# Two RMSNorms and a gate's constants, reordered in a hybrid two-layer trunk

**Profiler page.** The page is one execution under the profiler, slowest core; times in us unless marked ns, Lnnn a source line. Parts: engine busy times, 40 slices in busy tenths (PEclk is TensorE's granted clock), DMA queues, the critical chain, the costliest instruction groups (busy, mean ns, idle before and its releaser), DMA issues.

```text
span 1908.2 us, 34441 instructions
## 1 busy us (share of the span) xinstructions
PE 1812.4 (95%) x13336; PEld 1687.7 (88%) x13336; DVE 1527.5 (80%) x1864; ACT 1177.6 (62%) x1412; POOL 44.5 (2%) x37
## 2 busy tenths in 40 slices
PE   7999989989998999989998999999999999999997
PEld 7999979989998999979988889988888888988885
DVE  6986576855556887576769989899999989999996
ACT  4644356434444644446457776687878878887884
POOL 0011000000000010100000000000000000000000
PEclk9999989989999999989999999999999999999999
DMA  7536334455543545434568999899999999999995
GB/s 258 169 124 191 111 111 155 155 221 192 182 152 111 166 144 168 141 105 132 178 256 314 373 373 357 334 391 383 420 410 413 396 410 394 411 421 394 411 408 208
DMA packets 104902, 507.70 MB, mean 266 GB/s; under 512 B 16080, under 2 KB 32720, under 8 KB 57552
## 3 DMA queue, kind: packets, MB, share of 16 engines
q1 hardware_dynamic: 97392, 502.54, 69.1%
q10 hardware_dynamic: 7392, 3.54, 0.7%
HBM read 502.63 MB, written 3.41 MB: 265 GB/s over the span
## 4 chain that ended last, share of the span: by engine, by line
PE 34%; DVE 13%; issue 5%; ACT 0%; DVEq 0%; POOLq 0%; POOL 0%; ACTq 0%
PE banks_all L2145 17%; DVE wm_lo L2481 9%; PE banks_all L2190 6%; PE banks_all L2160 3%; PE banks_all L2175 2%; PE banks_all L2095 1%; PE banks_all L817 1%; PE banks_all L563 1%; PE banks_all L2118 1%; PE banks_all L798 1%; DVE w_lo L1167 1%; DVE acts L2493 1%; DVE work_c L1510 0%; DVE hm L2510 0%; DVE work_c L1512 0%
## 5 line engine op out<-in xcount | busy, mean ns | idle before, releaser
L2481 DVE TENSOR_TENSOR wm_lo<-ring,wm_hi 128x2048 fp32r<-128x2048 f32 x322 | 729.3, 2285 | 5.0 <-ACT wm_hi L2255 4.9
L2255 ACT ACTIVATE wm_hi<-ring 128x2048 fp32r<-128x2048 f32 x322 | 604.7, 1910 | 11.7 <-DMA ring<-moe_units 9.0
L1167 DVE TENSOR_TENSOR w_lo<-raw,w_hi 128x1024 fp32r<-128x1024 f32 x208 | 258.9, 1254 | 125.0 <-ACT w_hi L855 124.4
L2145 PE MATMUL banks_all<-wm_hi,xm 128*128 128x256 f32 x2016 | 291.0, 290 | 19.4 <-DVE xm L2450 18.9
L2145 PEld LDWEIGHTS banks_all<-wm_hi,xm 128*128 128x128 f32 x2016 | 267.1, 194 | 40.6 <-ACT wm_hi L2255 16.4
L855 ACT ACTIVATE w_hi<-raw 128x1024 fp32r<-128x1024 f32 x208 | 217.5, 1052 | 104.8 <-PE banks_all L798 35.3
L2145 PE MATMUL banks_all<-wm_lo,xm 128*128 128x256 f32 x1792 | 257.8, 287 | 9.7 <-DVE wm_lo L2481 9.5
L2145 PEld LDWEIGHTS banks_all<-wm_lo,xm 128*128 128x128 f32 x1792 | 234.5, 195 | 14.2 <-DVE wm_lo L2481 13.4
L563 PE MATMUL banks_all<-x_hi,w_hi 128*128 128x256 f32 x1088 | 162.3, 293 | 0.3 <-ACT x_hi L425 0.3
L563 PE MATMUL banks_all<-x_lo,w_hi 128*128 128x256 f32 x1088 | 155.1, 286 | 0.9 <-DVE x_lo L433 0.9
L563 PE MATMUL banks_all<-x_hi,w_lo 128*128 128x256 f32 x1088 | 153.5, 284 | 0.0
(11 more groups left out here) (380 smaller groups left out, 2335.9 us busy)
## 6 DMA issues: line engine op xcount, KB each, us to landing
ring<-moe_units SPq DMA_DIRECT2D x336, 1024.0 KB, 8.3
raw<-mix_units SPq DMA_DIRECT2D x208, 512.0 KB, 3.9
work_c<-dense_units SPq DMA_DIRECT2D x16, 1024.0 KB, 4.8
raw<-dense_units SPq DMA_DIRECT2D x12, 1024.0 KB, 4.8
dcv<-dense_units SPq DMA_DIRECT2D x5, 1024.0 KB, 4.7
h<-x SPq DMA_DIRECT2D x2, 512.0 KB, 4.1
gates<-cdiag SPq DMA_DIRECT2D x2, 512.0 KB, 7.9
flat_u<-work_e ACTq DMA_DIRECT2D x2, 512.0 KB
```

The costliest lines, as they stand in the source:

```text
L1167: o.run(dve.tensor_tensor(w_lo[pair_of(u)][cut], raw[u % MIX_SLOTS][cut], w_hi[pair_of(u)][cut].bitcast(F32), ALU.subtract), S["unit_lo"])
L2145: last = pe.matmul(out, x_st[a][:, k, :], w[b][:, k, :], start=(j == 0 and k == 0), stop=(j == len(products) - 1 and k == KD - 1))
L2255: act.activation(pair_at(p, place)[0], slot_at(place), ACT.Copy).then_inc(S["unit_hi"], 1)
L2481: dve.tensor_tensor(b, slot_at(place), a.bitcast(F32), ALU.subtract).then_inc(S["unit_lo"], 1)
```

**Starting point.**

| | us |
|---|---|
| median of 3 runs (1909.9 to 1910.44) | 1909.93 |
| the profiled execution's own time | 1910.36 |
| its span in the profile | 1908.2 |
| TensorE matmul busy | 1812.4 (95%) |
| VectorE busy | 1527.5 (80%) |
| ScalarE busy | 1177.6 (62%) |

**Task.**

```python
def rmsnorm(x, g, eps=EPS):
    xf = x.astype(jnp.float32)
    y = xf * lax.rsqrt(jnp.mean(xf * xf, axis=-1, keepdims=True) + eps)
    return (y * g.astype(jnp.float32)).astype(x.dtype)

    h = x
    for l in range(DEPTH):
        xn = rmsnorm(h, norm_mix[l])
        (aq, ak, av, bq, bk, bv, cx, cg, dq, dk, dv, dz, dbeta, da) = split_in_proj(xn @ w_in[l])
        ...
        o_c = rglru_mixer(cx, cg, c_conv_w[l], c_conv_b[l], c_w_a[l], c_b_a[l], c_w_x[l], c_b_x[l],
                          c_lambda[l])
        ...
        h = h + jnp.sum(gates * y_br, axis=2) @ w_out[l]
        xn = rmsnorm(h, norm_ffn[l])
        if l % 2 == 0:
            h = h + swiglu(xn, ffn_w1[l // 2], ffn_w3[l // 2], ffn_w2[l // 2])
        else:
            h = h + moe_swiglu(xn, router[l // 2], moe_w1[l // 2], moe_w3[l // 2], moe_w2[l // 2])
    return rmsnorm(h, norm_final)
```

**Change tried.** The transposes take h itself, without its row factor. The copy out of PSUM applies the channel gain. The row factor reaches all partitions as a row: VectorE makes a diagonal matrix of it (identity times factor), TensorE multiplies it by a matrix of ones, and VectorE multiplies the gained copy by the result. For the dense norm the squares are taken by column blocks, each once its quarter of the output projection has been added to h, and a small reduction adds the four sums. The low part of the first weight unit (`split_lo(0)`) stands behind the norm's split in all three places. Lambda's constants move from step 3 to step 8, behind the convolution's four taps (steps 4 to 7). The constant ones is loaded with the first piece of constants.

```diff
--- before.py
+++ after.py
@@ -142,7 +142,7 @@
         for i, step in enumerate(steps):
             at_half.setdefault(half + i, []).append(step)

-    put(3, ("lambdas", 0))
+    put(8, ("lambdas", 0))
     put(4, *[("c_conv", tap) for tap in range(TAPS)])
     put(9, ("c_gates", 0), ("c_gelu_arg", 0), ("c_gelu_arg", 1), ("c_gated", 0))
     put(12, ("c_gelu_tanh", 0), *[("c_decay", m) for m in range(NB)])
@@ -237,9 +237,9 @@
         def in_gates(b0, b1):
             return gates[:, b0:b1, :].rearrange("p k t -> p (k t)")

-        xs = in_gates(0, 8).rearrange("p (a d) -> p a d", a=TT)
+        diag = in_gates(0, 1).rearrange("p (t s) -> p t s", t=TT)
         xraw = gates[:, 8:16, :]
-        squares = in_gates(8, 12)
+        squares = in_gates(4, 8)
         cgate = gates[:, 16:20, :]
         cdg = in_gates(20, 24).rearrange("p (g c) -> p g c", g=8)
         cpad = in_gates(24, 29)[:, 0:NB * (SEQ + 3)].rearrange("p (b t) -> p b t", b=NB)
@@ -392,30 +392,51 @@
             pool.wait_ge(S["sumsq_ready"], TT)
             pool_rsqrt(pool, o, TT, 1.0, 1e-6, S["rstd_ready"])

-        def norm_pe(pe, S, xs):
-            pe.wait_ge(S["xs_ready"], TT)
-            for q in range(2):
-                for t in range(TT):
+        def norm_pe(pe, S, diag, arrives):
+
+            for t in range(TT):
+                arrives(t)
+                for q in range(2):
                     for k in range(4):
                         last = pe.transpose(psum[2 + 2 * q + t][:, k * P:(k + 1) * P],
-                                            xs[:, t, (4 * q + k) * P:(4 * q + k + 1) * P], ident)
+                                            h[:, t, (4 * q + k) * P:(4 * q + k + 1) * P], ident)
                     last.then_inc(S["xT_psum"], 1)
-
-        def norm_dve(dve, o, S, xs, xraw, gain, meanwhile=lambda: None):
-
-            dve.wait_ge(S["rstd_ready"], 1)
             for t in range(TT):
-                o.run(dve.tensor_scalar(xs[:, t, :], h[:, t, :], rstd[:, t:t + 1], None, ALU.mult),
-                      S["xs_ready"])
-            meanwhile()
-            for q in range(2):
-                for t in range(TT):
-                    dve.wait_ge(S["xT_psum"], 2 * q + t + 1)
+                pe.wait_ge(S["xs_ready"], t + 1)
+                pe.matmul(psum[6 + t][:, 0:P], ones, diag[:, t, :], start=True, stop=True
+                          ).then_inc(S["xT_psum"], 1)
+
+        def norm_dve(dve, o, S, diag, xraw, gain, sums=lambda: None):
+
+            for t in range(TT):
+                if t == 1:
+                    sums()
+                for q in range(2):
+                    dve.wait_ge(S["xT_psum"], 2 * t + q + 1)
                     o.run(dve.tensor_tensor(
                         xraw[:, 4 * q:4 * q + 4, t * P:(t + 1) * P],
                         psum[2 + 2 * q + t][:, :].rearrange("p (k s) -> p k s", k=4),
-                        gain[:, 4 * q:4 * q + 4].unsqueeze(2).to_broadcast([P, 4, P]), ALU.mult),
+                        gain[:, 4 * q:4 * q + 4].unsqueeze(2).to_broadcast([P, 4, P]), ALU.mult))
+            dve.wait_ge(S["rstd_ready"], 1)
+            for t in range(TT):
+                o.run(dve.tensor_scalar(diag[:, t, :], ident, rstd[:, t:t + 1], None, ALU.mult), S["xs_ready"])
+            o.settle()
+            for q in range(2):
+                for t in range(TT):
+                    dve.wait_ge(S["xT_psum"], 2 * TT + t + 1)
+                    cut = (slice(None), slice(4 * q, 4 * q + 4), slice(t * P, (t + 1) * P))
+                    o.run(dve.tensor_tensor(
+                        xraw[cut], xraw[cut],
+                        psum[6 + t][:, 0:P].unsqueeze(1).to_broadcast([P, 4, P]), ALU.mult),
                         S["xraw_ready"])
+
+        def column_squares(act, b):
+
+            act.wait_ge(S_MIX["f_out_taken"], b + 1)
+            for t in range(TT):
+                act.activation(gates[:, 2 * KD + TT * b + t, :],
+                               h[:, t, b * UC:(b + 1) * UC], ACT.Square, scale=DM ** -0.5,
+                               accum_out=ss[:, 4 * t + b:4 * t + b + 1]).then_inc(S_FFN["sumsq_ready"], 1)

         def norm_split_act(act, o, S):
             for q in range(2):
@@ -513,13 +534,13 @@
                     sp.dma_start(par[:, :], params[layer, :, :]).then_inc(S["small_loaded"], 16)
                     load_cdg()
                 else:
-                    sp.dma_start(con[:, 0:C_ONES], consts[:, 0:C_ONES]).then_inc(G["ident_loaded"], 16)
+                    sp.dma_start(con[:, 0:C_TRI], consts[:, 0:C_TRI]).then_inc(G["ident_loaded"], 16)
                     sp.dma_start(con[:, C_IOTA:C_COLS], consts[:, C_IOTA:C_COLS]).then_inc(G["ident_loaded"], 16)
                     sp.dma_start(par[:, :], params[layer, :, :]).then_inc(S["small_loaded"], 16)
                     load_unit(0)
                     load_unit(1)
                     load_cdg()
-                    sp.dma_start(con[:, C_ONES:C_IOTA], consts[:, C_ONES:C_IOTA]).then_inc(G["con_loaded"], 16)
+                    sp.dma_start(con[:, C_TRI:C_IOTA], consts[:, C_TRI:C_IOTA]).then_inc(G["con_loaded"], 16)
                 for u in range(0 if layer else 2, MIX_UNITS):
                     if not layer and u == 4:
                         sp.wait_ge(S["solved"], 1)
@@ -831,9 +852,10 @@
                     if layer:
                         pe.wait_ge(G["mixer_cleared"], 1)
                         pe.sem_inc(G["begun_again"], 1)
+                        norm_pe(pe, S, diag, lambda t: pe.wait_ge(S_FFN["h_ready"], 2 * t + 2))
                     else:
                         pe.wait_ge(G["ident_loaded"], 32)
-                    norm_pe(pe, S, xs)
+                        norm_pe(pe, S, diag, lambda t: pe.wait_ge(G[f"h_loaded{t}"], 16))
                     if layer:
                         pe.sem_inc(G["dense_left"], 1)

@@ -875,8 +897,11 @@
                     else:
                         norm_act(act, o, S, squares, lambda t: act.wait_ge(G[f"h_loaded{t}"], 16))
                         split_hi(0)
-                    split_hi(1)
+                    if layer:
+                        split_hi(1)
                     norm_split_act(act, o, S)
+                    if not layer:
+                        split_hi(1)
                     if layer:
                         act.sem_inc(G["dense_left"], 1)
                     split_hi(2)
@@ -1094,6 +1119,8 @@
                     split_hi(2 * (U_OUT + j) + 4)
                     if layer:
                         moe.head_act(act, j)
+                    elif j:
+                        column_squares(act, j - 1)

                 steps = {"stage": stage, "branch": branch, "out": project_out, "lambdas": lambdas,
                          "c_decay": c_decay, "c_sqrt": c_sqrt, "c_gelu_tanh": c_gelu_tanh, "d_tanh": d_tanh,
@@ -1174,8 +1201,6 @@
                         dve.sem_inc(G["begun_again"], 1)
                     o.run(dve.memset(dpad[:, :, 0:3], 0.0))
                     o.run(dve.memset(cpad[:, :, 0:3], 0.0))
-                    if layer:
-                        split_lo(0)

                     def meanwhile():
                         dve.wait_ge(S["small_loaded"], 16)
@@ -1183,12 +1208,14 @@
                         o.run(dve.tensor_scalar(half_ba, par_of("c_b_a"), 0.5, None, ALU.mult))
                         o.run(dve.tensor_scalar(half_bx, par_of("c_b_x"), 0.5, None, ALU.mult))
                         if not layer:
-                            split_lo(0)
-
-                    norm_dve(dve, o, S, xs, xraw, par_of("norm_mix"), meanwhile)
+                            dve.wait_ge(G["ident_loaded"], 32)
+
+                    meanwhile()
+                    norm_dve(dve, o, S, diag, xraw, par_of("norm_mix"))
                     norm_split_dve(dve, o, S)
                     if layer:
                         dve.sem_inc(G["dense_left"], 1)
+                    split_lo(0)
                     split_lo(1)
                     split_lo(2)

@@ -1618,8 +1645,9 @@
             @block.tensor
             def _(pe):
                 pe.wait_ge(M["half_done"], 2 * MIX_UNITS)
+                pe.wait_ge(M["f_out_taken"], DM // UC)
                 pe.sem_inc(G["mixer_left"], 1)
-                norm_pe(pe, S, xs)
+                norm_pe(pe, S, diag, lambda t: None)

                 def up(i, c_par, k, pair, start=False):

@@ -1714,7 +1742,7 @@
                     o = Order(act, S["act_own"])
                     act.wait_ge(M["half_done"], 2 * (MIX_UNITS - 1))
                     split_hi(0, 0, 0, 0)
-                    norm_act(act, o, S, squares, lambda t: act.wait_ge(M["f_out_taken"], DM // UC))
+                    column_squares(act, DM // UC - 1)
                     act.sem_inc(G["mixer_left"], 1)
                     norm_split_act(act, o, S)
                     split_hi(1, 1, 0, 1)
@@ -1730,7 +1758,11 @@
             @block.gpsimd
             def _(pool):
                 pool.sem_inc(G["mixer_left"], 1)
```

(18 more changed lines are left out.)

**Predicted.** TensorE was taken to set the pace in the mixers and dense block, the change acting where it waits. Terms -0.6 + 0.3 + 1.5 - 2.4 = -1.2 us of 1909.9 gave 1908.7 us, range 1905.8 to 1911.5.

**Outcome.** About level: a run takes 0.22% more time than it did.

The changed kernel takes 1915.70 us, the median of 12 runs (1912.22 to 1918.3), against 1910.76 us for 12 runs of the kernel before. The ratio is 1.0022, with a 95% interval of 1.0014 to 1.0031: slower by about 4.2 us (2.7 to 5.9; the two medians are 4.9 us apart). The profiled span grew from 1908.2 to 1913.0 us.

A forecast was written before the change was run, and what follows sets the result against it.

The forecast's parts named there:

- The constants behind the convolution free the gate matmuls of their waits: Both layers' gate matmuls: no more waits of 1.40 and 0.99 us for the convolution's last tap; 2.4 us gained.
- The way to the slower side: Constants share VectorE with gelu arguments and D convolution; late weight remainders, TensorE waits some 3 us per layer: 1914.5 us, chance 0.08.
- Layer 0's norm loses 1.5 us: First norm: products start near 12.1 to 12.4 as before, w_lo(0) ready near 18.5, its matmuls began at 16.93; 1.5 us lost.
- The dense norm gains 0.6 us: Dense block's norm: transposes start about 396.1, w_lo(0)'s product ends at 409.6 where it ended near 410.2; 0.6 us gained.
- The terms for the diagonals and the ones matmuls: Dense norm, after the gained copies: about 0.6 us for the two diagonals, 0.5 us for the ones matmuls.
- Layer 1's norm loses 0.3 us: Layer 1's norm: w_lo(0) comes near 606.5, about 0.3 us later than it was wanted.
- The expert part, two thirds of the span, is untouched: Mixture of experts, put at two thirds of the span: the change does not touch it.

**Why the prediction was right or wrong.**

**The main cause.** The kernel became slower, 1.0022 (1.0014 to 1.0031), chiefly because lambda's constants behind the convolution put a wait into ScalarE's program just ahead of the work that everything else needed. ScalarE waits 3.94 us for VectorE's sums and only then evacuates the gate matmuls; the next w_hi, the next w_lo, the gelu arguments and the D convolution follow one after another, each in the order of its engine. The D convolution starts at 61.99 us and not 57.24, and TensorE waits 4.04 us (0.23 before) for VectorE's result at the token transposes of branch D in layer 0 and 2.55 us in layer 1, with 1.5 us more for the clock that fell behind the first. With only the part that hangs on the sums moved behind the evacuation (ScalarE's wait, two exponentials, and VectorE's last four small operations), and the amount of work unchanged, these waits were 0.88 and 0.89 us and the kernel took 1910.11 us, a ratio of 0.9994 (0.9985 to 1.0003) to the kernel before. The Trainium skill, "Trainium Architecture — The Big Picture", section "Inside one NeuronCore", says that each engine has its own instruction stream and that they meet only in semaphores; the 3.94 us agree, since the gate matmuls ran from 43.54 us on, while ScalarE stood at a semaphore for something else until 48.58 and fetched nothing of them until 49.73.

The lateness of the D convolution isn't the constants' alone, and the two halves of the change don't add up. With the constants moved and the norms of before it started at 57.94 us (57.24 before), with the new norms and the constants in their old place at 61.18, with both at 61.99, and with both but ScalarE's wait moved at 58.83. New norms alone make VectorE and TensorE late together, and neither waits at the transposes (0.22 us); the moved constants bring TensorE forward again and leave VectorE late, and that is the wait of 4.04 us. So each half alone cost 0.0016 of the time (0.0006 and 0.0005 to 0.0026) and both together 0.0022.

**A second cause.** The first norm of the program loses too. With only the norms changed the kernel took 1913.95 us (1.0006 to 1.0026); with the first norm put back as well, 1911.07 us (0.9995 to 1.0013). The two intervals overlap, but the traces agree: 1.6 us later at the second half unit in the first, nothing in the second. In the changed kernel it was 2.6 us. The norm has a second price further on: w_lo(0), the low part of the first weights, frees the buffer for the next load. Behind the norm it is done 7 us later, so the load of the third unit is issued at 19.17 us and not 12.21, and ScalarE waits 4.10 us for it (1.28 before). That keeps VectorE late up to the convolution; it is read from the traces, and no run changed it alone.

Now the steps of the prediction.

- *The constants behind the convolution free the gate matmuls of their waits, 2.4 us gained if the displaced weight remainders (w_lo) keep their lead.* The gain at that place is real: TensorE made up 1.55 us there in layer 0 and 1.15 us in layer 1. **This is the step that failed**, in what it took for the price. It looked at the low parts of the weights, which did keep their lead, and not at what ScalarE, in whose program the constants also stand, would have to leave waiting; and not at the token transposes, where TensorE waited 0.23 us for VectorE already and where every us that VectorE comes later, and every us that TensorE comes earlier, turns into a wait. What came in place of the 2.4 us gained: waits of 4.04 and 2.55 us in the changed kernel, and with the constants moved alone waits of 2.59 and 1.55 us and 1913.24 us, 1.0016 (1.0005 to 1.0026).
- *The way to the slower side: TensorE waits some 3 us in each layer as the constants share VectorE with the gelu arguments and the D convolution, 1914.5 us.* The size came close to what happened (4.04 and 2.55 us), the mechanism was another: no remainder came late for TensorE, the wait was for silu at the token transposes, and most of it hung not on VectorE's load but on ScalarE's order. The near hit of the time is thus in part luck. It got 8 chances in 100. (With 3 us in each layer the forecast's own sum gives 1914.7.)
- *Layer 0's norm loses 1.5 us because w_lo(0) comes late.* The direction was right. Measured 2.6 us (1.6 to 2.6 in four kernels with this norm), and w_lo(0) was only 0.24 us of it as a wait. VectorE's products were forecast to start near 12.1 to 12.4 and started at 13.12, and the weight products ran at the lower clock until 19 us, 1.9 to 2.0 us for eight matmuls where 1.12 is the full rate. What w_lo(0) holds up besides, the next load, was put at nothing.
- *The dense norm gains 0.6 us.* Mis-sized: 2.2 us. The terms for the diagonals and the ones matmuls, 0.6 and 0.5 us, named no source; they measured 0.47 and 0.48. The forecast left the transposes at 3.67 us, a figure taken at the lower clock after 5.7 us without work. After a pause of 0.8 us they took 1.94 us.
- *Layer 1's norm loses 0.3 us.* Measured at its own products a gain of 0.3 us (3.96 us behind ahead of it, 3.68 behind it). But with the constants left ahead of the convolution, 0.9 us of it come back as a longer wait of the gate matmuls, 1.87 us against 0.99.
- *The expert part, two thirds of the span, is untouched.* Its program is untouched; it runs from 990 us on, which is 48% of the span. Its start and end stood 3.4 and 5.0 us later than before by TensorE's matmuls; single executions differ there by the stretches in which the clock falls.

The forecast's sum was -1.2 us, 1908.7 us, with a range up to 1911.5; the ratio says +4.2 us.

Open: in the kernel with the first norm of before and the constants ahead, the trace gains 1.9 us up to the middle of the experts, and the timed runs show none of it (1.0004, at best 0.9995). How much of the dense norm's 2.2 us is left in the end wasn't settled. That the lower clock in the first 20 us is caused by the earlier and more scattered start of TensorE was not tested either; in four kernels with the new first norm the first eight matmuls of the weight products took 2.04 or 2.05 us, in three with the old one 1.19, 1.48 and 1.70. How much of the loss the later load of the third unit makes is open too.

**What to carry to other kernels.**

When a chain between two engines is moved, price both programs: every operation behind a cross-engine wait, in the order of the engine that waits, is held for as long as the chain runs, here eight tanhs behind a wait of 3.94 us. Find the next place where the other engine is the late one before counting a gain: TensorE's 1.55 us at the gate matmuls bought only a longer wait at the transposes. And when a chain can't be avoided, take its late part out of the way of what is urgent, as moving ScalarE's wait for the sums behind the tanhs did for 5.4 us. Ask, too, what an operation frees when it ends: w_lo(0) moved behind the norm held back a load by 7 us.

**What the runs showed of the hardware.**

- A duration read at one clock doesn't hold at the other: sixteen transposes of 128x128 in float32 took 3.67 us at a granted clock of 0.50 and 1.94 us at 1.00, with the same shapes and as many instructions.
- In the first 14 us of the kernel before the windows view shows a granted clock of 1.00 while these sixteen transposes took 3.63 us, as at 0.50 elsewhere. The trace's first record of the clock is at 13.73 us there and at 19.76 us in the changed kernel, and ahead of it the view counts the clock as full. The durations, not the clock column, tell the level there.
- The clock also falls where TensorE's busy share gives no reason that the traces show. The same stretch of the same code, 102 to 109 us, in the kernel before and in the kernel in which only the part of the constants that hangs on the sums moved behind the tanhs (windows view, columns as above; the clock is the first number behind the brackets of the last engine):

```profile
102.00:109.00 7.00, 7.00 (x61) 7.00 (x61) 6.22 (x22) 4.38 (x6) 0.48 (x1) 1.00 0.09 35
```

```profile
102.00:109.00 7.00, 7.00 (x39) 7.00 (x39) 4.29 (x23) 1.43 (x4) 0.00 (x0) 0.58 0.23 77
```

TensorE counts as busy throughout in both, with 61 and 39 matmuls. In this execution of the second the fall came inside a row of 32 matmuls of 128x8; the kernel before ran the same row from 97.19 us on and no fall followed. The kernel with the first norm of before and the constants in their old place had 0.64 there and the changed kernel 1.00, so this doesn't follow the edits. In the two traces with such a stretch and no long pause ahead TensorE fell back by 3.1 us, of which 1.0 and 1.1 us were left at 150 us. The runs of one and the same kernel spread by 5 to 10 us here (before: 1906.28 to 1914.59), and a single trace is compared by stretches, not by its end.
